# Weight blocks fetched one by one (512 KB, rows of 4 KB) in place of pairs (1 MB, rows of 8 KB), in an eight-core decoder layer

**Trace summary.** How to read it: one execution, slowest core, us unless ns; L and a number is a source line. 1 busy time by engine, 2 the same in 40 slices (tenths; PEclk the granted TensorE clock), 3 DMA queues, 4 the chain that set the end, 5 groups by cost and what they waited for, 6 DMA issues and landing times.

```text
span 515.9 us, 8166 instructions; the slowest of 8 cores (508.0 to 515.9 us)
## 1 busy us (share of the span) xinstructions
PE 493.6 (96%) x2528; PEld 415.5 (81%) x2528; DVE 383.2 (74%) x494; ACT 327.8 (64%) x471; POOL 35.4 (7%) x66
## 2 busy tenths in 40 slices
PE   5799999999999999999999999999999999879995
PEld 5587888888888888988999888988888777658783
DVE  2487747766987778567988978985854888779894
ACT  3466444346445434588787888677665795767783
POOL 0003201110110000101121001000000000000000
PEclk9799999999999999999999999999999999999999
DMA  7998887447365635448965675996997979998961
GB/s 154 313 321 238 301 308 255 126 168 247 111 211 210 246 114 220 156 137 278 318 238 205 231 267 212 335 328 229 286 357 255 289 239 260 347 339 276 322 252 42
DMA packets 19450, 125.65 MB, mean 244 GB/s; under 512 B 2576, under 2 KB 2960, under 8 KB 4944
## 3 DMA queue, kind: packets, MB, share of 16 engines
q1 hardware_dynamic: 17712, 120.33, 69.3%
q0 software_dynamic: 1408, 4.46, 3.3%
q10 hardware_dynamic: 288, 0.34, 0.2%
HBM read 124.53 MB, written 0.59 MB: 243 GB/s over the span
## 4 chain that ended last, share of the span: by engine, by line
PE 76%; DMA 12%; DVE 4%; issue 4%; ACT 2%; SPq 1%; ACTq 0%; DVEq 0%
PE bank L423 21%; PE bank L425 21%; PE bank L424 21%; DMA raw<-in_weights 12%; PE bank L463 4%; DVE wsp L1083 3%; PE bank L464 2%; PE bank L646 1%; PE bank L526 1%; PE bank L489 1%; ACT wsp L804 1%; PE bank L750 1%; PE bank L632 1%; PE bank L544 1%; PE bank L731 1%
## 5 line engine op out<-in xcount | busy, mean ns | idle before, releaser
L804 ACT ACTIVATE wsp<-raw 128x1024 fp32r<-128x1024 f32 x214 | 221.0, 1058 | 114.8 <-PE bank L425 81.5
L1083 DVE TENSOR_TENSOR wsp<-raw,wsp 128x1024 fp32r<-128x1024 f32 x214 | 252.8, 1228 | 19.8 <-ACT wsp L804 18.7
L423 PE MATMUL bank<-wsp,hT 128*128 128x512 f32 x376 | 150.6, 401 | 13.2 <-DVE wsp L1134 7.0
L425 PE MATMUL bank<-wsp,hT 128*128 128x512 f32 x376 | 147.7, 393 | 0.0
L424 PE MATMUL bank<-wsp,hT 128*128 128x512 f32 x376 | 147.5, 392 | 0.0
L423 PEld LDWEIGHTS bank<-wsp,hT 128*128 128x128 f32 x376 | 71.3, 190 | 31.9 <-issue 18.0
L425 PEld LDWEIGHTS bank<-wsp,hT 128*128 128x128 f32 x376 | 71.2, 189 | 15.4
L424 PEld LDWEIGHTS bank<-wsp,hT 128*128 128x128 f32 x376 | 71.4, 190 | 13.8
L423 PE MATMUL bank<-wsp,actT 128*128 128x512 f32 x132 | 53.6, 406 | 0.3 <-DVE actT L1118 0.3
L425 PE MATMUL bank<-wsp,actT 128*128 128x512 f32 x132 | 52.1, 395 | 0.0
L424 PE MATMUL bank<-wsp,actT 128*128 128x512 f32 x132 | 52.0, 394 | 0.0
(11 more groups left out here) (172 smaller groups left out, 552.7 us busy)
## 6 DMA issues: line engine op xcount, KB each, us to landing
raw<-in_weights SPq DMA_DIRECT2D x107, 1024.0 KB, 7.1
ahead<-in_weights SPq DMA_DIRECT2D x3, 1024.0 KB, 12.7
rep<-rel_dram POOLq DMA_DIRECT2D x32, 64.0 KB, 3.6
raw<-in_weights SPq DMA_DIRECT2D x3, 512.0 KB, 13.4
xs<-in_x SPq DMA_DIRECT2D x1, 1024.0 KB, 22.8
memtok<-in_mem POOLq DMA_DIRECT2D x1, 1024.0 KB, 10.9
memx<-in_memT POOLq DMA_DIRECT2D x1, 1024.0 KB, 15.8
early<-in_xT SPq DMA_DIRECT2D x3, 256.0 KB, 10.9
```

What stands on the lines that cost most here:

```text
L423: pe.matmul(o, lhs[0], rhs[0], start=start, stop=False)
L425: return pe.matmul(o, lhs[1], rhs[0], start=False, stop=stop)
L804: e.activation(wsp[:, n % SPLIT, 0, :], come(n), ACT.Copy).then_inc(high_made, 1)
L1083: e.tensor_tensor(wsp[:, n % SPLIT, 1, :], come(n), wsp[:, n % SPLIT, 0, :].bitcast(F32), ALU.subtract).then_inc(low_made, 1)
```

**Starting point.**

| | us |
|---|---|
| median of 3 runs | 519.29 |
| lowest and highest run | 517.48, 536.51 |
| the profiled execution's own time | 517.58 |
| its span, slowest core (all cores) | 515.9 (508.0 to 515.9) |
| PE busy | 493.6 (96%) |
| DVE, ACT busy | 383.2 (74%), 327.8 (64%) |
| DMA, mean over the span | 244 GB/s, 125.65 MB in 19450 packets |

**Computes.**

```
x += 1/2 * SwiGLU_1(RMSNorm(x))
h  = RMSNorm(x)
[q | k | v | C | B | u | g_attn | g_conv] = h @ W_in
a  = SlidingWindowGQA(q, k, v; window 128, per-head sinks, T5 relative bias)
c  = B * conv3_causal(C * u)
x += (sigmoid(g_attn) * a + sigmoid(g_conv) * c) @ W_out
x += CrossAttn(RMSNorm(x), RMSNorm(mem))
x += 1/2 * SwiGLU_2(RMSNorm(x))
out = RMSNorm(x)
```

**Modification.** The weights lie in memory block by block, with rows of 4 KB, in place of pairs with rows of 8 KB. Each ring slot of one block has its own transfer and its own semaphore (8 in place of 4), and is fetched again when the block that lay in it has been split. The pairs for `ahead` remain one transfer each, from two blocks.

```diff
--- before.py
+++ after.py
@@ -108,7 +108,7 @@
 
 AHEAD_PAIRS = [FIRST[("down", 1, c)] // 2 for c in (1, 4, 7)]
 AHEAD_AT = [FIRST[("mv", 0)] + n for n in (10, 14, 18)]
-RING = [m for m in range(BLOCKS // 2) if m not in AHEAD_PAIRS]
+RING = [n for n in range(BLOCKS) if n // 2 not in AHEAD_PAIRS]
 
 
 def slot_end(i):
@@ -191,7 +191,7 @@
         bank = [ctx.enter_context(nc.psum_tensor(f"bank{n}", [P, HALF], F32))[:, :] for n in range(8)]
         rel_dram = nc.dram_tensor("rel_dram", (KEYS, P), BF16)
 
-        raw_in = [sem(f"raw_in{n}") for n in range(RAW // 2)]
+        raw_in = [sem(f"raw_in{n}") for n in range(RAW)]
         half_in = [sem(f"half_in{k}") for k in range(2)]
         first_in = {n: sem(f"first_in{n}") for n in range(1, HALVED)}
         xT_in = [sem(f"xT_in{n}") for n in range(len(XT_PARTS) - 1)]
@@ -261,7 +261,7 @@
 
             if n // 2 in AHEAD_PAIRS:
                 return ahead[:, 2 * AHEAD_PAIRS.index(n // 2) + n % 2, :]
-            return raw[:, (2 * RING.index(n // 2) + n % 2) % RAW, :]
+            return raw[:, RING.index(n) % RAW, :]
 
         def lows(n):
             return low_made, n + 1
@@ -320,15 +320,14 @@
         def _(sp):
             def fetch(k):
 
-                if k >= RAW // 2:
-                    sp.wait_ge(*lows(2 * RING[k - RAW // 2] + 1))
-                slot = 2 * k % RAW
-                sp.dma_start(raw[:, slot:slot + 2, :].rearrange("p a n -> p (a n)"), weights[RING[k], :, :]
-                             ).then_inc(raw_in[k % (RAW // 2)], 16)
+                if k >= RAW:
+                    sp.wait_ge(*lows(RING[k - RAW]))
+                sp.dma_start(raw[:, k % RAW, :], weights[RING[k], :, :]).then_inc(raw_in[k % RAW], 16)
 
             def fetch_ahead(k):
                 sp.wait_ge(block_done, END[("mk", 5)])
-                sp.dma_start(ahead[:, 2 * k:2 * k + 2, :].rearrange("p a n -> p (a n)"), weights[AHEAD_PAIRS[k], :, :]
+                n = 2 * AHEAD_PAIRS[k]
+                sp.dma_start(ahead[:, 2 * k:2 * k + 2, :], weights[n:n + 2, :, :].rearrange("a p n -> p a n")
                              ).then_inc(ahead_in[k], 16)
 
             def fetch_xT(n):
@@ -340,15 +339,15 @@
                 sp.dma_start(raw[:, 0, hs(k)], weights[0, :, hs(k)]).then_inc(half_in[k], 16)
             for n in range(1, HALVED):
                 fetch_xT(n + 1)
-                sp.dma_start(raw[:, n, :], weights[n // 2, :, n % 2 * BLOCK:(n % 2 + 1) * BLOCK]
+                sp.dma_start(raw[:, n, :], weights[n, :, :]
                              ).then_inc(first_in[n], 16)
-            for k, m in list(enumerate(RING))[HALVED // 2:]:
+            for k, n in list(enumerate(RING))[HALVED:]:
                 fetch(k)
-                if 2 * m == RAW - 2:
+                if n == RAW - 1:
                     sp.dma_start(xs[:, :, :], x).then_inc(x_in, 16)
-                if 2 * m in AHEAD_AT:
-                    fetch_ahead(AHEAD_AT.index(2 * m))
-                if 2 * m == FIRST[("gu", 1, 4)]:
+                if n in AHEAD_AT:
+                    fetch_ahead(AHEAD_AT.index(n))
+                if n == FIRST[("gu", 1, 4)]:
                     sp.wait_ge(block_done, END[("mv", 1)])
                     sp.dma_start(gfin[:, :], bass.AP(final_gain.tensor, 0, [[0, P], [1, D]])).then_inc(gfin_in, 16)
             sp.wait_ge(scaled_out[0], 1)
@@ -797,8 +796,8 @@
                     if n // 2 in AHEAD_PAIRS:
                         e.wait_ge(ahead_in[AHEAD_PAIRS.index(n // 2)], 16)
                     else:
-                        turn, slot = divmod(RING.index(n // 2), RAW // 2)
-                        e.wait_ge(raw_in[slot], 16 * (turn + (2 * slot >= HALVED)))
+                        turn, slot = divmod(RING.index(n), RAW)
+                        e.wait_ge(raw_in[slot], 16 * (turn + (slot >= HALVED)))
                     if n >= SPLIT:
                         e.wait_ge(block_done, n - SPLIT + 1)
                     e.activation(wsp[:, n % SPLIT, 0, :], come(n), ACT.Copy).then_inc(high_made, 1)
@@ -1502,7 +1501,7 @@
     limits = np.array([[STARTS[b], (STARTS + [WINDOW])[b + 1]] for b in range(BUCKETS)], np.float32)
     same = {
         "mem": tokens(mem[0]), "memT": channels(mem[0]),
-        "weights": blocks.reshape(BLOCKS // 2, 2, P, BLOCK).transpose(0, 2, 1, 3).reshape(-1, P, 2 * BLOCK),
+        "weights": blocks,
         "final_gain": final_norm,
         "consts": np.concatenate([gains.reshape(P, -1), table.reshape(P, -1), np.tile(limits, (4, 1)),
                                   channels(conv_w[0]).reshape(P, -1), np.tile(sinks.reshape(1, -1), (P, 1))], 1),
```

**After the run.** Change in run time: -1.4%.

| | before | after |
|---|---|---|
| median, us (4 runs each) | 518.38 | 511.58 |
| profiled execution's own time, us | 517.58 | 511.02 |
| its span, slowest core (all cores), us | 515.9 (508.0 to 515.9) | 509.3 (505.3 to 509.3) |
| PE busy, us | 493.6 | 492.7 |
| DMA packets | 19450 | 35243 |

The ratio is 0.986, 95% interval 0.9819 to 0.9902: 1.4% faster, in a range of 511 to 525 us that held it.

The account below looks back on a forecast made before the run. The prediction took TensorE to set the pace for most of the span, with transfers the limit only at the start and in the second feed-forward; -1.5 - 0.5 - 1.0 + 0.8 = -2.2 us from 519.29 gave 517 us, range 511 to 525.

Parts of the forecast that it names:

- no fewer bytes: Whole kernel: the change moves no fewer bytes; it only makes blocks usable earlier and refills slots one split sooner.
- a bound from TensorE's idle time: Start (19-37 us) and second feed-forward (420-495 us): better delivery could return at most about 6.6 us.
- the start: Start of the kernel, where transfers are the limit: first blocks usable earlier, about -0.5 us.
- the gain counted once: Second feed-forward, 420-463 us: with engines full, earlier requests only shift the queue, so about -1.5 us once, not per wait.
- the tail: Last pair's transfer, waiting 5.96 us: half the size lands some 1.5 us sooner, 1 us of it reaching the end.
- the cost of short rows: Full engines, 420-495 us: half-length rows and a completion per block take 1% off the rate, costing about 0.8 us.
- the strongest way to the other side: 19-37 and 420-495 us: saturated rate falls 10%, adding about 9 us, less 3 us gained: about 525 us; no separate chance.

Follow-up runs that it names:

- early use: The change, but a slot is refilled only when both blocks of its pair have been split; each block is used once landed: 513.34 us, ratio 0.9869.
- early refill: The change, but ScalarE waits for both blocks of a pair before copying the first; slots are refilled singly: 514.46 us, ratio 0.9875.
- The layout alone: The kernel before, with weights block by block in 4 KB rows; pairs still one 1 MB transfer, refilled and waited for as pairs: 517.60 us, ratio 0.9991.
- both waits by pairs: The change, with single 512 KB transfers, but blocks used and slots refilled only by pairs, as before: 518.11 us, ratio 0.9976.

**Why the prediction was right in direction and too small in size.**

**The cause.** The kernel became 1.4% faster (ratio 0.986, 518.38 to 511.58 us) because a block of weights no longer waits for its neighbour, at either end of its stay in the ring: ScalarE splits it as soon as it has landed, and its slot is requested again as soon as it has been split. With both of these waits put back, and the single transfers of 512 KB kept, the kernel took 518.11 us (ratio 0.9976, interval 0.9938 to 1.0014). With one put back it took 513.34 us (early use kept) and 514.46 us (early refill kept).

**Where it acts.** More than half of it lies in the second feed-forward, where a block feeds half as many matmuls as in the first. In 420-463 us TensorE's idle time, in the mean of the eight cores, fell from 3.08 us to 0.97 us; with one of the waits put back it was 2.32 and 2.15 us, with both 3.39 us. On the slowest cores of the two traces, which set the time, it fell from 5.2 to 1.2 us, and the second feed-forward from 101.6 to 97.4 us; in the mean of the cores that took 99.7 and 96.8 us.

**Right: no fewer bytes, and a bound from TensorE's idle time.** The forecast held that the bytes stay the same (125.65 MB before, 125.67 after). It added up TensorE's idle time in 19-37 us and in 420-495 us, where it took the DMA engines to be 0.95 to 1.00 busy (the row of 463-495 us shows 0.94), and put this sum, 6.6 us, as the most that better delivery could return there. In the second feed-forward the bound held: 5.6 us of the sum lie there, and the gain was 4.26 us. That the whole span also fell by 6.6 us is chance, since 2.35 us of that came before the second feed-forward, against 1.0 us of idle time counted at the start.

**Too small: the gain counted once.** The forecast held that where the DMA engines are full an earlier request only shifts the queue, and that the gain of one block's time therefore counts once: 1.5 us in 420-463 us. That is the step that was mis-sized; TensorE's idle time there fell by 4.0 us on the slowest core and 2.1 us in the mean. A full queue sets how fast bytes come, and this was nearly the same (336 GB/s before and 340 after in 434-463 us, mean of the cores). It does not set when a block may be used. With pairs, the first block could be used only when both had come. ScalarE then stood in a wait of up to 3.9 us, with the SiLU behind it in program order and, through it, TensorE's next products: VectorE's waits for the SiLU were 10.4 us in 411-516 us and fell to 3.0 us on the slowest cores, and from 9.8 to 4.6 us in the mean of the eight. That the SiLU was held up by a copy was said in the forecast, but not priced for each chunk of the feed-forward. With early use alone these waits were 5.4 us in the mean of the cores, with early refill alone 7.5, and with both waits put back 9.1: both shorten them, early use more. (On the slowest core of the run with early refill alone they were 10.2 us, but that core was an exception.) How early refill does it can be read in part. In 411-420 us, before the DMA engines are full, the weights came at 256 to 260 GB/s in the four traces of kernels with early refill there, and at 225 to 241 GB/s in the four without, in the mean of the cores. The difference, about 22 GB/s over 9 us, is 0.2 MB, or 0.6 us at 336 GB/s (an estimate). The rest of its share is shown only by its effect.

**Too small: the start.** 0.5 us was forecast. On the slowest cores of the two traces the second feed-forward began 2.35 us sooner. With pairs put back in the first feed-forward alone, the kernel lost 0.9 us of the gain in its median, which the intervals don't resolve, and 1.3 us in the mean span of its cores (standard error 0.3). So this term too was mis-sized, at about 1.3 us in place of 0.5. A part of it lies in 37-57 us, which the forecast didn't look at: TensorE's idle time there fell from 0.44 to 0.06 us in the mean of the cores. The rest of the 2.35 us may be the scatter of the start, which moves single cores by more than 3 us within one execution of either kernel. The granted clock of the two slowest cores is no explanation: it was 0.81 in 19-37 us before and 1.00 after, but the core of after had 0.82 in 0-19 us, where that of before had 1.00.

**Wrong: the tail.** A last transfer shorter by 1.5 us, with 1 us of it reaching the end, was forecast. The last weights on the chain took 7.08 us after and 5.96 us before, and from their landing to the last residual it was 9.3 us in both. The end moved with what came before it; this term gave nothing.

**Not refuted: the cost of short rows.** 0.8 us was forecast for rows of 4 KB and doubled completions, and 9 us in the strongest way to the other side. The layout alone, still in transfers of 1 MB, took 517.60 us (ratio 0.9991, interval 0.9955 to 1.0027); with the transfers halved too and all waits by pairs the ratio was 0.9976. So the 9 us are ruled out, and the time of the slowest core shows no cost. In the mean span of the cores the two kernels were 0.9 and 0.7 us longer than before (standard errors 0.24 and 0.4). A cost of the size that was forecast may thus be there, inside a gain that is larger.

**The sum.** Forecast were -1.5 - 0.5 - 1.0 + 0.8 = -2.2 us. The slowest cores' spans fell by 6.6 us, 4.26 us of it in the second feed-forward and 2.35 us before it. Both gains from single blocks were too small, the tail gave nothing, and the cost may be about right. That the errors partly cancelled, and that the range, down to 511 us, held the result only just, is luck.

**What to carry to other kernels.**

Size the unit that a ring hands over (its semaphore and its refill) by what the consumer takes at a time, not by what makes the largest transfer: here halving it cost under 1 us in the mean span of the cores, and the two waits that it removes gave 3.5 and 2.8 us there. Where a stage has its DMA engines full and TensorE still idles, look at whether data that has landed is held back by a semaphore that covers more, and at what stands behind the waiting copy in the program order of its engine. To find which half of such a change works, put its waits back one by one and then together: here the time with either one put back (513.34 and 514.46 us) still held most of the gain, and only with both put back (518.11 us) did it show that nothing else was in it.

**What the runs showed of the hardware that was not expected.**

Halving the transfers and the rows left the rate nearly unchanged under load from eight cores. In 434-463 us at a DMA share of 1.00 the eight-core mean was 336 GB/s before (8 KB rows, 1 MB), 333 GB/s with the layout alone (4 KB rows, 1 MB) and 340 GB/s after (4 KB rows, 512 KB). With 512 KB used and refilled by pairs it was 328 GB/s, one core at 303; over 420-463 us the four had 317, 316, 324 and 314 GB/s. Packets of the weights' queue rose from 17712 to 33504 and their share of the engines only from 69.3% to 72.6% (75.6% with both waits by pairs):

```profile
q1 hardware_dynamic: 33504, 120.34, 72.6%
```

The Trainium skill, "DMA: Bandwidth & Descriptors", section "Bandwidth", advises batching to at least 1 MiB for at least 75% of peak, from transfers issued by GpSimd on a single core. This case's runs, with transfers issued by SyncE on eight cores, don't show a loss at 512 KB (340 against 336 GB/s), and the measurement decides. A reason may be that several transfers are under way at a time: after the change a block took 6.9 us (median) from issue to landing, while at 340 GB/s its bytes take 1.5 us (an estimate).

In two of the eight cores the granted clock of TensorE was 0.94 in 434-463 us before, and 1.00 in all eight after. In core 2 before:

```profile
434.00:463.00 29.00, 26.94 (x115) 21.56 (x114) 23.38 (x26) 21.41 (x28) 0.00 (x0) 0.94 1.01 337
...
436.00:440.00 4.00, 2.44 (x11) 1.69 (x9) 1.60 (x3) 3.12 (x5) 0.00 (x0) 1.00 1.03 377
440.00:444.00 4.00, 3.51 (x10) 2.81 (x11) 3.75 (x4) 2.52 (x4) 0.00 (x0) 0.69 1.02 307
444.00:448.00 4.00, 4.00 (x18) 3.13 (x17) 3.12 (x5) 3.18 (x5) 0.00 (x0) 0.89 0.98 363
```

TensorE was idle for 1.56 us in 436-440 us, and then its clock fell to 0.69 of full speed in 440-444 us, a mean of its two levels, 1.2 and 2.4 GHz. Core 2 made 115 matmuls in 434-463 us, 121 after the change. With both waits by pairs put back, two of the eight cores showed 0.94 again in this stretch. So on some cores a part of the gain may be that the clock stayed at its upper level; how large that part is was not measured by itself. On the slowest core of before (core 0) the clock was 1.00 there, so its gain does not come from it.
